# A streaming encoder trunk: the block mask moves from rows of the contraction into a matmul of its own

## The chip, the cores and the metric

One core of a Trainium2 chip runs the whole kernel. The metric is the device time of one execution in microseconds (us); less is better.

## What is computed

One inference step of a two-layer encoder, for one new stream of 512 frames (the prefill, "prompt") and for eight running streams with 16 new frames each (the "samples"), whose past holds 256 frames. All data are float32. A layer is a SwiGLU half step, a token mixer and another SwiGLU half step. The token mixer has a gated linear attention (GLA, 4 heads) and a latent attention (MLA, 8 heads), and the change is in the second. Cut to what matters:

```python
CHUNK, MLA_HEADS, MLA_NOPE, MLA_ROPE, MLA_V = 64, 8, 64, 32, 64

def mla_attend(q_nope, q_pe, q_pos, k_nope, k_pe, v, k_pos):
    s = jnp.einsum('bqhd,bkhd->bhqk', q_nope, k_nope) + jnp.einsum('bqhr,bkr->bhqk', q_pe, k_pe)
    s = s.astype(jnp.float32) * MLA_SCALE
    mask = (k_pos[None, :] // CHUNK) <= (q_pos[:, None] // CHUNK)
    s = jnp.where(mask[None, None], s, -jnp.inf)
    p = jax.nn.softmax(s, axis=-1).astype(v.dtype)
    return jnp.einsum('bhqk,bkhv->bqhv', p, v)
```

A query sees the keys of its own chunk of 64 frames and of all earlier ones. In a block of 128 queries with the keys up to its own end, only one corner is masked: queries 0 to 63 of the block must not see the last 64 keys. The samples need no mask.

## The kernel before

Each engine has its own program, written out by hand, and semaphores order them; `Signal.wait(engine, layer, k)` waits for the k-th sending of a signal in a layer. The activations lie in SBUF with features on partitions and the 640 tokens (512 + 8 x 16) along the free dimension. The weights come in units of 128 x 1024 (`raw`, loaded by SP); ScalarE casts each to its high part `w_hi` (`feed` in the mixer, L483), GpSimd subtracts to get the low part `w_lo` (L442), and TensorE multiplies in three f32r passes (`mm3`, L887 to L889). The attention proper is done with plain f32 matmuls; each of these shows as two records of PE and two weight loads (PEld).

The token mixer of a layer ends with these steps:

- VectorE applies the rotary embedding (`rope`, three instructions, L1751, L1753, L1755) to `kg` and to the eight heads of queries; ScalarE copies the other 64 rows into `q_h`. `q_h` and `k_h` have 128 partitions: 0 to 63 the plain part, 64 to 95 the rotary part, 96 to 127 a mask. ScalarE's queue loads these mask rows in each layer (L726, L727), after it has waited for `o_mm`, since `q_h` and `k_h` lie over buffers of the GLA group. The product of the mask rows adds -1e30 to the masked corner of every head.
- VectorE clears the rows of `kg` beside the rotary part and copies the samples' queries to `q_pe` (L1768 to L1772). TensorE transposes the new latents (L1240) and multiplies `uk_t` (padded with zero rows to 128) with the samples' queries (L1249), ScalarE copies the result to `q_abs`.
- A loop of 40 items over TensorE: 8 samples, then 8 heads x 4 blocks of 128 queries of the prefill. In turn `it` TensorE does the transposes of item `it-3` (L1294), the values of `it-4` (samples L1311, prefill L1321) and the scores of `it` (samples L1268 to L1275, prefill L1282). VectorE takes the maximum of `it` (L1807) and then normalises item `it-1` (L1821); ScalarE does the exponentials (L816) and the copies out of the transposes (L830). A sample's score ends in two matmuls with `q_pe` and 128 rows, of which 32 are not zero.
- The projection with `w_out`.

In all other places the code is the same in both kernels. In the modulation, `ada_select` (L908) uses a stationary of 18 partitions; the gate of GLA (L1023) one of 16.

Of the kernel before, what the change touches and what calls it, by code (L numbers as in the profile page):

```python
# [11 lines left out]
P = 128  # L12
D = 1024
DC = D // P
SEQ, NDEC, DSEQ, PAST = 512, 8, 16, 256
NT = SEQ + NDEC * DSEQ
# [55 lines left out]
def build(nc, xT, cT, lng, bada, fing, selc, wmain, wada, scanm, gk2_in, gains_in, tri_in, bd_in, seqm_in,  # L72
          ident_in, qmask_in, kmask_in, cs_in, ukT, wuv_in, past_kT, past_v, past_pe, s0_in,
          y_out, ckv_out, kpe_out, glap_out, glas_out):
    with ExitStack() as ctx:
# [11 lines left out]
        def new(name, shape, dt=F32):  # L87
            return sb(name, shape, dt)[0]
# [37 lines left out]
        seqm = new("seqm", [P, NDEC])  # L126
        ident = new("ident", [P, P])
        elast = new("elast", [P, NCH + NDEC])
        mx = new("mx", [P, 4])
# [47 lines left out]
        q_abs = in_a("q_abs", [P, KL, NDEC, MH * DSEQ], 21504)  # L177
        uk_t = in_a("uk_t", [P, MH, KL * P], 0)
        p_s = [in_a(f"p_s{i}", [P, 3 * P], 30720 + 1536 * i) for i in range(4)]
# [19 lines left out]
        kg = in_b("kg", [P, NT], 52736)  # L199
        q_h = in_b("q_h", [P, MH, NT], 0)  # L200
        k_h = in_b("k_h", [P, MH, SEQ], 20480)
        cs = in_b("cs", [P, NT], 36864)
# [14 lines left out]
        pv = [sb(f"pv{i}", [P, 2, KL * P], at=a + 2048)[0] for i, a in enumerate(past_at)]  # L217
        pp_t = [sb(f"pp_t{i}", [P, PAST], at=a + 4096)[0] for i, a in enumerate(past_at)]
        q_pe = in_n("q_pe", [P, NDEC, MH * DSEQ], 0, 6)
        o_hi = in_n("o_hi", [P, DC, NT], 0, 0, F32R)  # L220
# [53 lines left out]
        def signal(name, per_layer):  # L274
# [71 lines left out]

        scan_in, cs_ld, mask_in, uk_in, uv_in, kv_st, gla_st, s_in = (
            sem(n) for n in ("scan_in", "cs_ld", "mask_in", "uk_in", "uv_in", "kv_st", "gla_st", "s_in"))
        keys_in = [sem(f"keys_in{i}") for i in range(NPB)]
# [30 lines left out]
        def _(sp):  # L380
# [24 lines left out]
            for dst, src in ((gains, gains_in), (tri, tri_in), (bd, bd_in),  # L405
                             (seqm, seqm_in), (ident, ident_in)):
                sp.dma_start(dst[:], src).then_inc(cst_in, 16)
# [70 lines left out]
        def _(act):  # L478
# [90 lines left out]
            def mix_act(l):  # L569
# [154 lines left out]
                act.dma_start(cs[:], cs_in).then_inc(cs_ld, 16)  # L724
                o_mm.wait(act, l, 5)
                act.dma_start(q_h[96:P, :, :], qmask_in).then_inc(mask_in, 16)  # L726
                act.dma_start(k_h[96:P, :, :], kmask_in).then_inc(mask_in, 16)  # L727
                for h in range(MH):
                    if h % 2 == 0:
                        if h < 4:  # L730
                            feed(U_UQ + h // 2)
                    for s in range(2):
                        if h % 2 and s:
                            act.wait_ge(wslot_free, l * LAYER_U + FFN_U + U_UQ + h // 2 + 5)
                        else:
                            q_mm.wait(act, l, 3 * (h // 2) + 2 * (h % 2) + s)
                        qh_out.send(act.mul(q_h[0:NOPE, h, cols[s]], bank[QBANKS[h][s]][0:NOPE, 0:HALF], MLA_SCALE))
                    if h == 2:
                        kpe_done.wait(act, l, 1)
                        act.dma_start(kpe_out[bass.ds(l, 1)].rearrange("l r n -> (l r) n"), kg[NOPE:96, :])\  # L740
                            .then_inc(kv_st, 16)
                    if h == 7:
                        kpe_copied.send(act.copy(k_h[NOPE:96, :, :], kg[NOPE:96, 0:SEQ].unsqueeze(1)
                                                   .broadcast_to((ROPE, MH, SEQ))))
                def load_keys(i):
                    n = i % NPB
                    if i >= NPB:
                        s_mm.wait(act, l, i - NPB)
                    at = l * NDEC + i
                    for dst, src in ((pk_t[n][:], past_kT[bass.ds(at, 1)].rearrange("a p c n -> (a p) c n")),  # L750
                                     (pp_t[n][:], past_pe[bass.ds(at, 1)].rearrange("a p n -> (a p) n"))):
                        act.dma_start(dst, src).then_inc(keys_in[n], 16)
# [128 lines left out]
        def _(pe):  # L881
# [95 lines left out]
            def mix_pe(l):  # L977
# [265 lines left out]
                pe.wait_ge(uk_in, 16 * l + 16)  # L1243
                pe.wait_ge(mask_in, 32 * l + 32)
                for n in range(4):
                    kh_out.wait(pe, l, 2 * n + 1)
                    c, hh = n // 2, n % 2
                    for h in range(4 * hh, 4 * hh + 4):
                        mm = pe.matmul(bank[(1, 4, 2, 3)[n]][:, (h % 4) * P:(h % 4 + 1) * P],  # L1249
                                       uk_t[:, h, c * P:(c + 1) * P], q_h[:, h, SEQ:NT], start=True, stop=True)  # L1250
                    qa_mm.send(mm)

                def scores(it):
# [7 lines left out]
                    if it < NDEC:  # L1261
# [4 lines left out]
                        for c in range(KL):  # L1266
# [17 lines left out]

# [89 lines left out]
            ada_select(DEPTH * ADA_PRO - 1)  # L1374
            pe.wait_ge(cst_in, 16 * 5)
            stats(0)
# [10 lines left out]
        def _(dve):  # L1387
# [139 lines left out]
            def mix_dve(l):  # L1527
# [350 lines left out]
            ada_bias(DEPTH * ADA_PRO - 1, 1, slice(4 * ADA_PRO - 4, 4 * ADA_PRO))  # L1878
            dve.wait_ge(cst_in, 16 * 5)
            with dve.Fori(0, DEPTH) as l:  # L1880
# [17 lines left out]
def layout(inputs):  # L1898
# [24 lines left out]
    for l in range(DEPTH):  # L1923
        for nm in ("1", "mix", "2"):
            if nm == "mix":
# [19 lines left out]
                uvs.append(uv.transpose(1, 0, 2))  # L1945
                ukts.append(np.pad(ukv[:, :, :NOPE].transpose(2, 1, 0), ((0, P - NOPE), (0, 0), (0, 0))))
                main.append(tiles(f["w_out"][l]))
# [20 lines left out]
    a["pastv"] = ckv.reshape(DEPTH * NDEC, 2, P, KL * P).transpose(0, 2, 1, 3)  # L1968
    a["pastpe"] = np.pad(kpe.reshape(DEPTH * NDEC, PAST, ROPE).transpose(0, 2, 1), ((0, 0), (NOPE, P - 96), (0, 0)))
    a["s0"] = f["state_gla"].reshape(DEPTH, NDEC, 2, P, GV).transpose(0, 2, 3, 1, 4).reshape(2 * DEPTH, P, NDEC, GV)  # L1970
# [7 lines left out]
def shape_constants():  # L1978
# [12 lines left out]
    cs[96:P] = np.concatenate([-np.sin(ang), np.sin(ang)])  # L1991
    tq = np.arange(NT)
    qmask = np.where((tq[None] < SEQ) & (tq[None] % P < CH) & (tq[None] // P == np.arange(32)[:, None]), SHARP, 0.0)
    tk = np.arange(SEQ)
    kmask = (tk[None] % P >= CH) & (tk[None] // P == np.arange(32)[:, None])
    return {
# [3 lines left out]
        "seqm": (i[:, None] // DSEQ == np.arange(NDEC)[None]).astype(one),  # L2000
        "ident": np.eye(P, dtype=one), "cs": cs,
        "qmask": np.ascontiguousarray(np.broadcast_to(qmask[:, None], (32, MH, NT)).astype(one)),
        "kmask": np.ascontiguousarray(np.broadcast_to(kmask[:, None], (32, MH, SEQ)).astype(one)),
    }


_INS = ["xT", "cT", "lng", "bada", "fing", "selc", "wmain", "wada", "scanm", "gk2", "gains", "tri",
        "bd", "seqm", "ident", "qmask", "kmask", "cs", "ukT", "wuv", "pastkT", "pastv", "pastpe", "s0"]

# [25 lines left out]
```

## Time and profile before

| | |
|---|---|
| median of 3 runs | 2980.55 us (2978.17 to 2980.73) |
| the profiled execution | 2978.17 us, span 2976.2 us, mean granted clock 0.967 |
| busy share | PE 94%, PEld 89%, DVE 43%, ACT 32%, POOL 30% |
| mask loads | `q_h` 640 KB and `k_h` 512 KB, once in each layer, 6.9 and 9.3 us to landing |
| `uk_t` loads | 1024 KB in each layer |
| `pp_t` loads | 128 KB, 16 times |

PE is TensorE's matmul row, PEld its weight loads, DVE VectorE, ACT ScalarE, POOL GpSimd, SP the engine that issues the weight loads from memory. PE's row is pipelined: a matmul's record is longer than the step to the next, so starts are to be compared, not durations. The granted clock is a share of 2.4 GHz. "issue" as a releaser means that the profile shows nothing for which the engine waited. "x8" counts records, two for each f32 matmul.

### The profile page before, as it was taken

What the parts mean: (1) busy time and instruction counts of PE and PEld (TensorE: products, weight loads), DVE (VectorE), ACT (ScalarE), POOL (GpSimd) and SP (SyncE); (2) the same over time, 40 slices, a digit from 0 to 9 for tenths busy, and PEclk for the clock granted to TensorE, in tenths of its full rate; (3) what the DMA queues carried; (4) which work ended last, traced back from release to release, by engine and by line L of the source; (5) the groups of instructions that cost most, each with busy time, mean ns of one, the idle gap of its engine ahead of it and who ended that gap; (6) DMA issues with size and microseconds to landing.
All of it is one profiled execution on the core that took longest, in us unless ns stands there. A gap on an engine that the chain in (4) does not pass through costs nothing.

```text
span 2976.2 us, 49155 instructions
## 1 busy us (share of the span) xinstructions
PE 2798.5 (94%) x18292; PEld 2660.1 (89%) x18292; DVE 1293.6 (43%) x2187; ACT 939.3 (32%) x1412; POOL 896.1 (30%) x362
## 2 busy tenths in 40 slices
PE   6899999989879989999989999998997998999997
PEld 4799999989867889999989999998986788999996
DVE  7742342462574353232364334245257535323234
ACT  6541221233344332111243222133334533211112
POOL 0233233343110233333343323334321113333333
PEclk8999999989989989999989999998998998999998
DMA  9533333322141112222224233332213201222223
GB/s 337 193 116 100 127 113 104 108 83 81 47 147 44 43 57 78 66 83 71 71 85 143 98 114 127 100 113 85 76 50 116 87 29 57 71 76 80 78 64 106
DMA packets 81891, 284.71 MB, mean 96 GB/s; under 512 B 9963, under 2 KB 12939, under 8 KB 81099
## 3 DMA queue, kind: packets, MB, share of 16 engines
q1 hardware_dynamic: 71307, 259.35, 26.6%
q10 hardware_dynamic: 10432, 23.27, 2.6%
q8 instruction: 103, 1.69, 0.2%
q14 instruction: 49, 0.40, 0.0%
HBM read 276.12 MB, written 6.46 MB: 95 GB/s over the span
## 4 chain that ended last, share of the span: by engine, by line
PE 88%; DVE 5%; issue 4%; ACT 2%; DMA 1%; ACTq 0%; SPq 0%; DVEq 0%
PE bank L887 24%; PE bank L889 24%; PE bank L888 24%; PE bank L896 5%; PE bank L1321 1%; PE bank L1282 1%; PE bank L908 1%; DVE n_lo L1434 1%; PE bank L1294 1%; DVE r_t L1751 1%; PE bank L1311 1%; DVE q_h L1755 1%; PE bank L1038 1%; PE bank L1040 1%; PE bank L1039 1%
## 5 line engine op out<-in xcount | busy, mean ns | idle before, releaser
L442 POOL TENSOR_TENSOR w_lo<-raw,w_hi 128x1024 fp32r<-128x1024 f32 x340 | 856.1, 2530 | 2064.3 <-ACT w_hi L483 2064.3
L887 PE MATMUL bank<-n_hi,w_hi 128*128 128x320 f32 x3264 | 1020.5, 313 | 56.9 <-DVE n_lo L1434 56.9
L888 PE MATMUL bank<-n_lo,w_hi 128*128 128x320 f32 x3264 | 1015.9, 311 | 0.0
L889 PE MATMUL bank<-n_hi,w_lo 128*128 128x320 f32 x3264 | 1015.6, 311 | 0.0
L887 PEld LDWEIGHTS bank<-n_hi,w_hi 128*128 128x128 f32 x3264 | 619.2, 190 | 66.8 <-DVE n_lo L1434 64.0
L888 PEld LDWEIGHTS bank<-n_lo,w_hi 128*128 128x128 f32 x3264 | 619.8, 190 | 1.9
L889 PEld LDWEIGHTS bank<-n_hi,w_lo 128*128 128x128 f32 x3264 | 619.4, 190 | 0.0
L483 ACT CAST w_hi<-raw 128x1024 fp32r<-128x1024 f32 x340 | 346.0, 1046 | 564.4 <-PE bank L889 511.4
L887 PE MATMUL bank<-h_hi,w_hi 128*128 128x320 f32 x1408 | 435.7, 309 | 0.0
L889 PE MATMUL bank<-h_hi,w_lo 128*128 128x320 f32 x1408 | 435.1, 309 | 0.0
L888 PE MATMUL bank<-h_lo,w_hi 128*128 128x320 f32 x1408 | 435.1, 309 | 0.0
L1500 DVE TENSOR_TENSOR hf<-sil,bank 128x320 f32<-128x320 f32 x176 | 85.8, 487 | 751.3 <-ACT sil L552 750.3
L552 ACT ACTIVATE sil<-bank 128x320 f32<-128x320 f32 x176 | 76.8, 438 | 896.5 <-PE bank L889 896.3
L887 PEld LDWEIGHTS bank<-h_hi,w_hi 128*128 128x128 f32 x1408 | 264.3, 188 | 0.1
L888 PEld LDWEIGHTS bank<-h_lo,w_hi 128*128 128x128 f32 x1408 | 264.3, 188 | 0.0
L889 PEld LDWEIGHTS bank<-h_hi,w_lo 128*128 128x128 f32 x1408 | 264.3, 188 | 0.0
L1506 DVE TENSOR_TENSOR h_lo<-hf,h_hi 128x320 f32 x176 | 232.0, 1318 | 21.6
L1397 DVE TENSOR_TENSOR a_lo<-araw,a_hi 128x1024 fp32r<-128x1024 f32 x144 | 208.6, 1485 | 17.5 <-ACT a_hi L489 16.9
L1463 DVE SCALAR_TENSOR_TENSOR x<-bank,mod_g,x 128x192 f32<-128x192 f32 x112 | 46.8, 418 | 281.7 <-PE bank L889 281.2
L489 ACT CAST a_hi<-araw 128x1024 fp32r<-128x1024 f32 x144 | 145.4, 1048 | 35.2 <-PE bank L896 25.0
L1458 DVE SCALAR_TENSOR_TENSOR x<-bank,mod_g,x 128x320 f32<-128x320 f32 x112 | 61.6, 550 | 212.3 <-PE bank L889 212.3
L896 PE MATMUL bank<-a_hi,c_st 128*128 128x512 f32 x288 | 120.9, 420 | 25.3 <-DVE a_lo L1397 25.3
(238 smaller groups left out, 2775.5 us busy)
## 6 DMA issues: line engine op xcount, KB each, us to landing
raw<-in_wmain SPq DMA_DIRECT2D x340, 512.0 KB, 3.6
araw<-in_wada SPq DMA_DIRECT2D x144, 512.0 KB, 4.9
pk_t<-in_pastkT ACTq DMA_DIRECT2D x16, 256.0 KB, 3.9
pv<-in_pastv ACTq DMA_DIRECT2D x16, 256.0 KB, 4.2
x<-in_xT SPq DMA_DIRECT2D x1, 2560.0 KB, 14.9
y<-y_sb SPq DMA_DIRECT2D x1, 2560.0 KB, 7.5
s_s<-in_s ACTq DMA_DIRECT2D x4, 512.0 KB, 4.1
uk_t<-in_ukT ACTq DMA_DIRECT2D x2, 1024.0 KB, 6.2
```

What stands on the lines that cost most here:

```text
L442: pool.tensor_tensor(w_lo[slot][:], raw[slot % 2][:].rearrange("p (c m) -> p c m", m=P), w_hi[slot][:].bitcast(F32), ALU.subtract).then_in ...
L483: act.copy(w_hi[slot][:], raw[slot % 2][:].rearrange("p (c m) -> p c m", m=P)).then_inc(whi_done, 1)
L489: act.copy(a_hi[s % 4][:], araw[s][:].rearrange("p (c m) -> p c m", m=512)).then_inc(ahi_done, 1)
L552: act.activation(sil[s][:], bank[2 * s][:, 0:HALF], ACT.Silu).then_inc(sil_done, 1)
L887: pe.matmul(out, w_hi[w][:, c, :], r_hi, start=first, stop=False)
L888: pe.matmul(out, w_hi[w][:, c, :], r_lo, start=False, stop=False)
L889: return pe.matmul(out, w_lo[w][:, c, :], r_hi, start=False, stop=last)
L896: mm = pe.matmul(dst[:, :], c_st[:, 2 * k + c, :], w[s][:, c, :], start=(k == 0 and c == 0 and w is a_hi), stop=(k == 3 and c == 1 and w i ...
L1397: dve.tensor_tensor(a_lo[s % 4][:], araw[s][:].rearrange("p (c m) -> p c m", m=512), a_hi[s % 4][:].bitcast(F32), ALU.subtract).then_inc(a ...
L1458: dve.scalar_tensor_tensor(out=x[:, m, cols[0]], in0=y0[:, 0:HALF], scalar=mod_g[:, m, 0:1], in1=x[:, m, cols[0]], op0=ALU.mult, op1=ALU.a ...
L1500: dve.tensor_tensor(hf[s][:], sil[s][:], bank[2 * s + 1][:, 0:HALF], ALU.mult)\
L1506: dve.tensor_tensor(h_lo[:, hid, cols[s]], hf[s][:].unsqueeze(1), h_hi[:, hid, cols[s]].bitcast(F32), ALU.subtract)\
```

## The change

The mask rows leave `q_h` and `k_h`, which shrink to 96 partitions, and with them the two loads and the semaphore `mask_in`. A constant `mrow` (one partition: 64 times -1e30 and 64 times 0, then 64 ones) is loaded once at the start. Behind each prefill score a matmul with a contraction over one row adds the product of both parts of `mrow` to the last 64 keys. Zero rows that only padded go as well: `uk_t` to 64 partitions, `pp_t` and `q_pe` to the 32 rows that are used (partitions 64 to 95), and the two `memset`s on `kg`. The wait for `o_mm` on ScalarE moves behind the first `feed` of the query weights.

```diff
@@ act
                 act.dma_start(cs[:], cs_in).then_inc(cs_ld, 16)
-                o_mm.wait(act, l, 5)
-                act.dma_start(q_h[96:P, :, :], qmask_in).then_inc(mask_in, 16)
-                act.dma_start(k_h[96:P, :, :], kmask_in).then_inc(mask_in, 16)
                 for h in range(MH):
...
+                        if h == 0 and s == 0:
+                            o_mm.wait(act, l, 5)
                         qh_out.send(act.mul(q_h[0:NOPE, h, cols[s]], bank[QBANKS[h][s]][0:NOPE, 0:HALF], MLA_SCALE))
...
-                                     (pp_t[n][:], past_pe[bass.ds(at, 1)].rearrange("a p n -> (a p) n"))):
+                                     (pp_t[n][NOPE:96, :], past_pe[bass.ds(at, 1)].rearrange("a p n -> (a p) n"))):
@@ pe
                 pe.wait_ge(uk_in, 16 * l + 16)
-                pe.wait_ge(mask_in, 32 * l + 32)
...
-                                       uk_t[:, h, c * P:(c + 1) * P], q_h[:, h, SEQ:NT], start=True, stop=True)
+                                       uk_t[:, h, c * P:(c + 1) * P], q_h[0:NOPE, h, SEQ:NT], start=True, stop=True)
...
-                        q = q_pe[:, i, :]
-                        pe.matmul(b[:, 0:PAST], q, pp_t[n][:, :], start=False, stop=True, skip_group_check=True)
-                        s_mm.send(pe.matmul(b[:, PAST:PAST + DSEQ], q, kg[:, new], start=False, stop=True,
+                        q = q_pe[NOPE:96, i, :]
+                        pe.matmul(b[:, 0:PAST], q, pp_t[n][NOPE:96, :], start=False, stop=True, skip_group_check=True)
+                        s_mm.send(pe.matmul(b[:, PAST:PAST + DSEQ], q, kg[NOPE:96, new], start=False, stop=True,
                                             skip_group_check=True))
...
-                        s_mm.send(pe.matmul(b[:, 0:w], q_h[:, h, qt * P:(qt + 1) * P], k_h[:, h, 0:w],
-                                            start=True, stop=True))
+                        pe.matmul(b[:, 0:w], q_h[:, h, qt * P:(qt + 1) * P], k_h[:, h, 0:w], start=True, stop=False,
+                                  skip_group_check=True)
+
+                        s_mm.send(pe.matmul(b[:, w - CH:w], mrow[0:1, 0:P], mrow[0:1, P:P + CH], start=False, stop=True,
+                                            skip_group_check=True))
@@ dve
-                dve.memset(kg[0:32, SEQ:NT], 0.0)
-                dve.memset(kg[96:P, SEQ:NT], 0.0)
-                qh_out.wait(dve, l, 15)
-                dve.wait_ge(mask_in, 32 * l + 32)
-                qpe_out.send(dve.tensor_copy(q_pe[:, :, :].rearrange("p i (h t) -> p h i t", t=DSEQ),
-                                             q_h[:, :, SEQ:NT].rearrange("p h (i t) -> p h i t", t=DSEQ)))
+                qpe_out.send(dve.tensor_copy(q_pe[NOPE:96, :, :].rearrange("p i (h t) -> p h i t", t=DSEQ),
+                                             q_h[NOPE:96, :, SEQ:NT].rearrange("p h (i t) -> p h i t", t=DSEQ)))
@@ layout
+    mrow = np.zeros((1, P + CH), one)
+    mrow[0, :CH] = SHARP
+    mrow[0, P:] = 1.0
```

SP's list of constants at the start gets `mrow` as its sixth load, and the waits for `cst_in` ask for six.

## Rows read from the trace of the kernel before

**Rows 1.** The page, part 4: the chain that ended last, by engine.

```profile
PE 88%; DVE 5%; issue 4%; ACT 2%; DMA 1%; ACTq 0%; SPq 0%; DVEq 0%
```

**Rows 2.** Windows, layer 1: window, length, busy PE PEld DVE ACT POOL, PEclk, DMA.

```profile
895.00:930.00 35.00, 33.15 (x236) 29.90 (x235) 17.13 (x60) 14.02 (x54) 4.61 (x2) 1.00 0.29 88
930.00:985.00 55.00, 51.68 (x300) 32.91 (x298) 28.66 (x87) 27.35 (x86) 0.00 (x0) 1.00 0.00 1
```

**Rows 3.** The chain of waits, one head (start, length, what).

```profile
943.98 1.07 PE bank L1282 x2
...
946.35 0.55 PE bank L1294 x3
...
947.54 0.63 PE bank L1282 x2
...
951.38 1.07 PE bank L1282 x2
```

**Rows 4.** Waits in the prefill part (total, times, longest).

```profile
PE bank L1294 <- DVE p_p L1821: 3.3, 8, 0.7
```

**Rows 5.** Timeline of TensorE around one `sel` group (start, length).

```profile
147.71 0.31 PE L887 MATMUL bank<-n_hi,w_hi 128*128 128x320 f32 x1
...
148.00 0.31 PE L889 MATMUL bank<-n_hi,w_lo 128*128 128x320 f32 x1
148.24 1.05 PE L908 MATMUL bank<-sel,ev 18*128 18x9 f32 x8
149.22 0.41 PE L887 MATMUL bank<-n_hi,w_hi 128*128 128x320 f32 x1
149.48 0.31 PE L888 MATMUL bank<-n_lo,w_hi 128*128 128x320 f32 x1
...
148.24 0.96 PEld L908 LDWEIGHTS bank<-sel,ev 18*128 18x128 f32 x8 [0.19 <-issue]
```

**Rows 6.** The tile `sel`: idle before its weight loads (us, times).

```profile
  issue: 9.3, 35
```

**Rows 7.** Timeline of weight loads at changes of shape.

```profile
715.37 1.91 PEld L1023 LDWEIGHTS bank<-kg,w_gk 16*128 16x128 f32 x8 [0.19 <-issue]
...
943.91 0.30 PEld L1282 LDWEIGHTS bank<-k_h,q_h 128*128 128x128 f32 x2 [0.17 <-issue]
```

**Rows 8.** Timeline of PE, scores of one sample.

```profile
905.39 0.29 PE L1270 MATMUL bank<-ckv,q_abs 128*128 128x16 f32 x2
905.53 0.68 PE L1274 MATMUL bank<-pp_t,q_pe 128*128 128x256 f32 x2
```

**Rows 9.** Timeline of PE around the `uk_t` matmuls.

```profile
887.65 0.44 PE L1240 MATMUL bank<-ident,ckv 128*128 128x128 f32 x2 [3.27 <-DVE v_m L1786]
...
894.15 0.69 PE L1268 MATMUL bank<-pk_t,q_abs 128*128 128x256 f32 x2 [0.87 <-ACT q_abs L788]
```

**Rows 10.** Instructions of VectorE by tile (ns min/median/max).

```profile
L1755 DVE TENSOR_TENSOR q_h<-q_h,r_t x32: 482/483/1834, 856.9 to 2310.8; 32x320 f32<-32x320 f32 x32
...
L1772 DVE COPY q_pe<-q_h x2: 696/1502/2309, 883.1 to 2313.1; 128x1024 f32<-128x1024 f32 x2
```

**Rows 11.** Timeline of VectorE, layer 2, and of GpSimd, layer 1.

```profile
2312.67 0.17 DVE L1768 MEMSET kg<- 32x128 f32 x1
...
2313.08 0.70 DVE L1772 COPY q_pe<-q_h 128x1024 f32<-128x1024 f32 x1
...
882.17 2.68 POOL L442 TENSOR_TENSOR w_lo<-raw,w_hi 128x1024 fp32r<-128x1024 f32 x1 [24.28 <-ACT w_hi L483]
```

**Rows 12.** Timeline of ScalarE.

```profile
849.10 1.05 ACT L483 CAST w_hi<-raw 128x1024 fp32r<-128x1024 f32 x1 [1.55 <-PE bank L889]
```

**Rows 13.** Windows: narrow passes in a row; a pause of PE and what follows.

```profile
780.00:784.40 4.40, 4.40 (x64) 3.59 (x62) 0.49 (x1) 1.36 (x2) 0.00 (x0) 1.00 0.00 0
793.00:797.00 4.00, 0.00 (x0) 0.00 (x0) 2.15 (x5) 3.92 (x9) 0.00 (x0) 0.87 0.00 0
797.00:801.00 4.00, 3.72 (x36) 3.72 (x38) 3.76 (x10) 2.54 (x3) 0.00 (x0) 0.50 0.02 4
```

More of the change, by code:

```diff
@@ L72, in build @@
 def build(nc, xT, cT, lng, bada, fing, selc, wmain, wada, scanm, gk2_in, gains_in, tri_in, bd_in, seqm_in,
-          ident_in, qmask_in, kmask_in, cs_in, ukT, wuv_in, past_kT, past_v, past_pe, s0_in,
+          ident_in, mrow_in, cs_in, ukT, wuv_in, past_kT, past_v, past_pe, s0_in,
           y_out, ckv_out, kpe_out, glap_out, glas_out):
@@ L127, in build @@
         ident = new("ident", [P, P])
+        mrow = new("mrow", [1, P + CH])
         elast = new("elast", [P, NCH + NDEC])
@@ L177, in build @@
         q_abs = in_a("q_abs", [P, KL, NDEC, MH * DSEQ], 21504)
-        uk_t = in_a("uk_t", [P, MH, KL * P], 0)
+        uk_t = in_a("uk_t", [NOPE, MH, KL * P], 0)
         p_s = [in_a(f"p_s{i}", [P, 3 * P], 30720 + 1536 * i) for i in range(4)]
@@ L199, in build @@
         kg = in_b("kg", [P, NT], 52736)
-        q_h = in_b("q_h", [P, MH, NT], 0)
-        k_h = in_b("k_h", [P, MH, SEQ], 20480)
+        q_h = in_b("q_h", [96, MH, NT], 0)
+        k_h = in_b("k_h", [96, MH, SEQ], 20480)
         cs = in_b("cs", [P, NT], 36864)
@@ L217, in build @@
         pv = [sb(f"pv{i}", [P, 2, KL * P], at=a + 2048)[0] for i, a in enumerate(past_at)]
-        pp_t = [sb(f"pp_t{i}", [P, PAST], at=a + 4096)[0] for i, a in enumerate(past_at)]
-        q_pe = in_n("q_pe", [P, NDEC, MH * DSEQ], 0, 6)
+        pp_t = [sb(f"pp_t{i}", [96, PAST], at=a + 4096)[0] for i, a in enumerate(past_at)]
+        q_pe = in_n("q_pe", [96, NDEC, MH * DSEQ], 0, 6)
         o_hi = in_n("o_hi", [P, DC, NT], 0, 0, F32R)
@@ L345, in build @@
         olo = signal("olo", 9)
-        scan_in, cs_ld, mask_in, uk_in, uv_in, kv_st, gla_st, s_in = (
-            sem(n) for n in ("scan_in", "cs_ld", "mask_in", "uk_in", "uv_in", "kv_st", "gla_st", "s_in"))
+        scan_in, cs_ld, uk_in, uv_in, kv_st, gla_st, s_in = (
+            sem(n) for n in ("scan_in", "cs_ld", "uk_in", "uv_in", "kv_st", "gla_st", "s_in"))
         keys_in = [sem(f"keys_in{i}") for i in range(NPB)]
@@ L405, in _ @@
             for dst, src in ((gains, gains_in), (tri, tri_in), (bd, bd_in),
-                             (seqm, seqm_in), (ident, ident_in)):
+                             (seqm, seqm_in), (ident, ident_in), (mrow, mrow_in)):
                 sp.dma_start(dst[:], src).then_inc(cst_in, 16)
@@ L1374, in _ @@
             ada_select(DEPTH * ADA_PRO - 1)
-            pe.wait_ge(cst_in, 16 * 5)
+            pe.wait_ge(cst_in, 16 * 6)
             stats(0)
@@ L1878, in _ @@
             ada_bias(DEPTH * ADA_PRO - 1, 1, slice(4 * ADA_PRO - 4, 4 * ADA_PRO))
-            dve.wait_ge(cst_in, 16 * 5)
+            dve.wait_ge(cst_in, 16 * 6)
             with dve.Fori(0, DEPTH) as l:
@@ L1945, in layout @@
                 uvs.append(uv.transpose(1, 0, 2))
-                ukts.append(np.pad(ukv[:, :, :NOPE].transpose(2, 1, 0), ((0, P - NOPE), (0, 0), (0, 0))))
+                ukts.append(ukv[:, :, :NOPE].transpose(2, 1, 0))
                 main.append(tiles(f["w_out"][l]))
@@ L1968, in layout @@
     a["pastv"] = ckv.reshape(DEPTH * NDEC, 2, P, KL * P).transpose(0, 2, 1, 3)
-    a["pastpe"] = np.pad(kpe.reshape(DEPTH * NDEC, PAST, ROPE).transpose(0, 2, 1), ((0, 0), (NOPE, P - 96), (0, 0)))
+    a["pastpe"] = kpe.reshape(DEPTH * NDEC, PAST, ROPE).transpose(0, 2, 1)
     a["s0"] = f["state_gla"].reshape(DEPTH, NDEC, 2, P, GV).transpose(0, 2, 3, 1, 4).reshape(2 * DEPTH, P, NDEC, GV)
@@ L1991, in shape_constants @@
     cs[96:P] = np.concatenate([-np.sin(ang), np.sin(ang)])
[L1992 to L1995, printed above, removed]
+    mrow = np.zeros((1, P + CH), one)
+    mrow[0, :CH] = SHARP
+    mrow[0, P:] = 1.0
     return {
@@ L2000, in shape_constants @@
         "seqm": (i[:, None] // DSEQ == np.arange(NDEC)[None]).astype(one),
-        "ident": np.eye(P, dtype=one), "cs": cs,
-        "qmask": np.ascontiguousarray(np.broadcast_to(qmask[:, None], (32, MH, NT)).astype(one)),
-        "kmask": np.ascontiguousarray(np.broadcast_to(kmask[:, None], (32, MH, SEQ)).astype(one)),
+        "ident": np.eye(P, dtype=one), "mrow": mrow, "cs": cs,
     }
 _INS = ["xT", "cT", "lng", "bada", "fing", "selc", "wmain", "wada", "scanm", "gk2", "gains", "tri",
-        "bd", "seqm", "ident", "qmask", "kmask", "cs", "ukT", "wuv", "pastkT", "pastv", "pastpe", "s0"]
+        "bd", "seqm", "ident", "mrow", "cs", "ukT", "wuv", "pastkT", "pastv", "pastpe", "s0"]
 def kernel(**inputs):
```

## The prediction

> **What bounds the kernel now.** I read the page first. The chain that ended last lies 88% on PE [rows 1], so time is to be had or lost where PE works without a gap; what another engine does matters only where PE waits for it. The table by stage comes next. The change touches the token mixer, which runs once in each of two layers. Its attention has two stretches, the sample part (35 us) and the prefill part (55 us), and in both PE is busy about 94% of the time at full clock [rows 2], and no DMA of note in the second; layer 2 looks the same.
>
> Then the chain inside the prefill part, to see what a step of it waits for. One head is four score matmuls of 128, 256, 384 and 512 keys, and the 512-wide ones follow at 943.98 and 951.38, so a head takes 7.40 us [rows 3]. Of these the chain leaves PE once: after the 512-wide scores it goes through VectorE (maximum, reciprocal, normalisation) back to the transposes at 946.35. From there to the next 512-wide scores it is PE alone. The waits of the whole part say how long PE really stands at that place: 3.3 us in 8 waits, the longest 0.7 us at the tail, so seven waits hold 2.6 us in a layer [rows 4]. That is all the slack PE has there.
>
> **The added mask matmuls.** Before, the mask cost nothing on PE: it lay in rows 96 to 127 of a contraction that streams the same columns with 128 rows as with 96. Now each prefill score, 8 heads times 4 query blocks times 2 layers = 64, gets a second f32 matmul with one row of contraction, 128 stationary columns and 64 moving ones. No row of before has K=1. The nearest is the `sel` matmul of the modulation (K=18, 9 columns, eight passes in a row) amid K=128 matmuls. Steady passes there start 0.145 apart (two steps are 0.29); L889 starts at 148.00, the eight passes at 148.24, and the second pass behind them at 149.48 where it would have been at 148.29 [rows 5]. Eight passes cost 1.19 us. Inside the group a pass starts every (1.05 - 0.25)/7 = 0.114 us, so a group of two (an f32 matmul is two records) costs 1.19 - 6 x 0.114 = 0.51. For 64 columns in place of 9 I add 55 x 0.86 ns = 0.05 to the second pass alone, since the first is shorter than the step anyway; 0.86 ns is (1.07 - 0.63)/2 over the 256 columns between the score widths [rows 3]. That makes **0.55 us** each.
>
> Of this, most is not the work but the change of shape: the weight load stood idle 0.19 us ahead of the K=18 group [rows 5], while the K=128 matmul of 16 columns, just as narrow, is entered with no gap [rows 8]. The same happens where the 64-column stationary of the values gives way to the 128-column one of the scores, 0.17 us, and ahead of the K=16 matmul of L1023, 0.19 us [rows 7]. I read it as a drain of the array at each change between narrow and full tiles, once on the way in and once out. The Trainium skill (TensorEngine Tiling (Array Packing), Tiling Modes) says that a change of tiling mode drains TensorE; the trace agrees, with 0.19 and 0.17 us.
>
> Bounds of the price: below, the K=128 matmul of 16 columns, which takes 0.14 us from 905.39 to 905.53 [rows 8], plus 48 x 0.86 ns in the one pass that shows = 0.18; above, all the idle that stands ahead of the `sel` groups, 9.3/35 = 0.27 us [rows 6], the whole step of 0.26 behind one (149.22 to 149.48 [rows 5]) and two passes at 0.114: 0.76. I take 0.55, since the K=18 group is nearest in kind. A smaller price comes from the Trainium skill (TensorEngine Tiling (Array Packing), Performance Considerations): about 60 cycles per matmul, one column lasting as long as 60. As an estimate from that page this is 0.05 us for two passes, and the masks would add 3 us in all.
>
> Sum: 64 x 0.55 = 35.2. What can be hidden is the wait for VectorE: scores become ready later, but PE reaches the waiting transposes later still (the mask of the next scores is in between), so the 2.6 us per layer go, 5.2 in two. Once that cover is used up, every mask counts in full. **+30.0 us.**
>
> **The narrowed contractions.** The score matmuls go from K=128 to 96, which I cost at nothing: the K=18 load of 128 columns runs at the same 0.11 step as any, and duration goes by columns. The sample scores end in two `q_pe` matmuls which now have K=32 at partition 64: the same work with a change of shape in front and behind. PE has no gap in this stretch (at 905.39 and 905.53 the pairs follow each other with no wait shown [rows 8]). From the K=18 group [rows 5]: entry 0.09 (148.24 - 148.00 - 0.15), exit 0.07 (its last pass starts at 148.24 + 1.05 - 0.25 = 149.04, the next at 149.22, which is 0.18 less the step of 0.114), and up to 0.11 of weight load that no longer hides; 0.16 to 0.27, taken 0.25, times 16 samples = **+4.0 us**. The 32 `uk_t` matmuls of a layer go to K=64 together; PE waits for VectorE before them (3.27) and for ScalarE after them (0.87) [rows 9], so the two changes are mostly covered; what moves the copies of `q_abs` is the entry: 0.15 x 2 = **+0.3 us**.
>
> **What VectorE loses.** Two `memset`s of `kg`, from 2312.67 to the copy at 2313.08 [rows 11]: 0.41 us in a layer, on the chain through the ropes to the transposes of L1240. In layer 2 it is gained. In layer 1 the copy of `q_pe` behind them takes 2.31 us in place of 0.70 [rows 10], since it starts while GpSimd's subtraction runs from 882.17 to 884.85 and ends just after it [rows 11]; starting 0.4 sooner it would wait for the same end. So **-0.4 us** in all, between 0 and -0.8. The copy itself goes to 32 partitions with the same 1024 elements each: no gain. Its removed waits (`qh_out`, `mask_in`) were met.
>
> **What is moved or no longer loaded.** Both mask loads a layer (32 partitions x 8 x 640 and x 512 floats, 1.2 MB), half of `uk_t` and three quarters of `pp_t` go. They ran in the shadow: PE is never shown waiting for any. ScalarE's queue loses their two issues, but the cast behind them stood until 849.10 for PE's L889 [rows 12]. The moved `o_mm` wait now lies behind that cast and is long met by then, so neither the cast nor the GpSimd subtraction and the weight load of SP behind it start sooner. SP issues one more load of 768 bytes at the start, under 0.5 us of its queue; its weight loads there wait for VectorE. All 0.
>
> **Sum.** 30.0 + 4.0 + 0.3 - 0.4 = +33.9. The profiled execution took 2978.17 us (span 2976.2), so 3012.1; the median of the runs is 2.4 above it: **3014.5 us**, 1.1% slower. A measurement of this kernel tells about 0.2% (6 us) from no change.
>
> **Rivals.**
> *No drain for a narrow contraction* (0.09). Then a mask is 0.18 and nothing is added to the samples: 64 x 0.18 = 11.5, less 16 x 0.18 = 2.9 hidden (one mask of each head falls into the wait), less 0.4: +8.2, 2989. For it: the K=18 row could owe its delay to its own waits. Against: L1023 (K=16) and the change from values to scores have it too [rows 7].
> *A narrow matmul is nearly free* (0.04). Streaming alone: 2 x 64 x 0.86 ns = 0.11, x 48 that are not hidden = 5.3 less 0.4: +5, 2985, within 0.2%. The 60 cycles per matmul of the Trainium skill (TensorEngine Tiling (Array Packing), Performance Considerations) come near to this.
> *The clock falls* (0.04). Narrow tiles leave PE standing for a third of the part. The stretch behind a pause of PE shows clock 0.50, that is 1.2 GHz in place of 2.4 [rows 13]. If half of the prefill part ran so, 26 us a layer would come on top: 3066. Against: 64 narrow passes of 32 columns in a row kept the clock at 1.00 [rows 13].
> *Faster* (0.03). VectorE's rope chain collides with GpSimd: one of its instructions lasts 1.83 where 0.48 is usual, and the copy 2.31 where 0.70 is the least [rows 10]; three such hits a layer at 1.35 to 1.61 are some 4.5 us. If the cast, free of the `o_mm` wait, ran earlier, GpSimd's subtraction would be over before the ropes: -9. It decides only if a mask costs under 0.05 us; then 2971. Against: the cast waits for PE, not for `o_mm` [rows 12].
>
> **How the numbers follow.** The forecast has 0.80. Its own range takes a mask from 0.40 to the upper bound: 25.6 less 5.2 plus 3 gives 3004, and 64 x 0.76 = 48.6 less 5.2 plus 8 for the samples gives 3032. To leave out no more than 2 in 10, I reach down to the rival without drain and leave out the last of the upper bound: 2988 to 3029. Slower is 0.80 + 0.09 + 0.04, less 0.04 because the drainless rival lies only 2 us above the threshold: 0.89. Same is 0.04 + 0.03, faster 0.03 + 0.01.
>
> **What would show it.** L1282's companion on its own line, 128 records, start to start with the transposes behind it about 0.5 us more than now; idle "issue" of about 0.2 us ahead of its weight load and of the next transposes'; a head of about 9.2 us (7.40 + 4 x 0.55 - 2.6/7); no more wait of PE L1294 for VectorE; a sample 0.25 longer than now; clock 1.00 in both parts; the rest of the span unchanged within 1 us. If the head stays under 8.2 us, the drain is wrong; if the clock shows less than 1.00, the third rival holds.

## The result, and the profile after

The changed kernel takes 3027.65 us in the median of 4 runs (3026.95 to 3030.24), before beside it 2980.34; the ratio is 1.0166, with a 95% interval of 1.0152 to 1.018. Slower was right; the size was not: +47.3 us against a forecast of +33.9, and by the ratio just above the upper end of the range (3029/2980.55 = 1.0163). The profiled execution of after is one of 3033 us, some 5 us above its median.

The chain still lies on PE, with 89% where it was 88% [rows 1] (the page, part 4).

The chain of waits through one head, columns as in [rows 3]. L1281 is the score, L1284 the mask, L1296 the transposes, L1323 the values:

```profile
973.01 0.26 PE bank L1296
...
974.29 1.06 PE bank L1281 x2
975.34 0.36 PE bank L1284 x2
975.70 0.37 PE bank L1296 x2
...
977.21 0.48 PE bank L1296 x3
...
983.12 1.05 PE bank L1281 x2
```

And of the chain before, the single transpose and the values ahead of a 512-wide score:

```profile
950.25 0.11 PE bank L1294
950.36 1.02 PE bank L1321 x8
```

From one 512-wide score to the next it is 983.12 - 974.29 = 8.83 us, where it was 7.40 [rows 3]. Each mask stands in the chain with 0.36, and nothing but PE is left in this head: the eight waits for VectorE of [rows 4] are down to two in the whole part (the waits of PE, 945 to 1015 us):

```profile
PE bank L1296 <- DVE p_p L1819: 0.9, 2, 0.6
```

The weight loads (timeline) stand idle ahead of most loads at which the shape changes, as in [rows 7], the mask's included:

```profile
974.22 0.30 PEld L1281 LDWEIGHTS bank<-k_h,q_h 96*128 96x128 f32 x2 [0.17 <-issue]
...
978.83 0.29 PEld L1284 LDWEIGHTS bank<-mrow 1*128 1x128 f32 x2 [0.33 <-issue]
```

A sample: the transposes, one group in each turn of the loop (timeline of PE):

```profile
920.24 0.55 PE L1296 MATMUL bank<-ident,p_s 128*128 128x128 f32 x3
...
924.03 0.55 PE L1296 MATMUL bank<-ident,p_s 128*128 128x128 f32 x3
```

3.79 us from turn to turn, and in the kernel before (its timeline, the same item):

```profile
906.19 0.53 PE L1294 MATMUL bank<-ident,p_s 128*128 128x128 f32 x3
909.77 0.53 PE L1294 MATMUL bank<-ident,p_s 128*128 128x128 f32 x3
```

3.58, so +0.21. Up to here all is near the forecast: 8 heads x 1.43 and 8 samples x 0.21 are 13.1 us a layer, 26 in two. The rest is in another view, the windows of after (columns as in [rows 2]):

```profile
892.00:896.00 4.00, 4.00 (x21) 4.00 (x20) 3.19 (x3) 1.63 (x4) 1.35 (x1) 0.50 0.39 133
...
916.00:920.00 4.00, 4.00 (x22) 3.84 (x22) 0.42 (x2) 0.78 (x5) 0.00 (x0) 0.74 0.20 74
920.00:944.00 24.00, 22.70 (x160) 19.72 (x158) 11.34 (x40) 8.24 (x32) 0.00 (x0) 1.00 0.11 34
944.00:948.00 4.00, 3.93 (x15) 2.35 (x15) 0.85 (x3) 0.97 (x4) 0.00 (x0) 0.67 0.00 0
948.00:952.00 4.00, 4.00 (x35) 3.82 (x34) 0.78 (x3) 0.56 (x2) 0.00 (x0) 0.50 0.00 0
952.00:956.00 4.00, 4.00 (x27) 2.63 (x24) 0.96 (x3) 0.99 (x2) 0.00 (x0) 0.97 0.02 4
956.00:1010.00 54.00, 53.70 (x280) 33.29 (x279) 25.06 (x77) 24.77 (x79) 0.00 (x0) 1.00 0.00 1
```

The granted clock stands at 0.50, that is 1.2 GHz in place of 2.4, for over 20 us from the `uk_t` group through the first samples, and for some 7 us more where the samples end; layer 2 shows the same. PE is busy nearly all that while, which is why its busy share (94% before and after) shows nothing. What PE did there (timeline):

```profile
890.08 0.44 PE L1240 MATMUL bank<-ident,ckv 128*128 128x128 f32 x2 [3.39 <-DVE v_m L1784]
890.45 6.93 PE L1248 MATMUL bank<-q_h,uk_t 64*128 64x128 f32 x32
898.24 1.22 PE L1267 MATMUL bank<-pk_t,q_abs 128*128 128x256 f32 x2 [0.87 <-ACT q_abs L788]
...
944.07 0.40 PE L1323 MATMUL bank<-pt_p,v_m 128*64 128x128 f32 x2 [1.37 <-DVE o_lat L1823]
...
948.68 3.70 PE L1341 MATMUL bank<-o_lat,w_uv 128*64 128x128 f32 x32
```

The K=64 group takes 6.93 us where the K=128 one took 5.37 (timeline of before, below), a sample's first score pair 1.22 where it took 0.69 [rows 9]. Both stretches begin behind a pause of PE, 3.39 and 1.37 us, and before had both pauses too. There the clock fell behind the first one in one layer alone, and was back within 4 us (the group, then windows of before):

```profile
887.92 5.37 PE L1249 MATMUL bank<-q_h,uk_t 128*128 128x128 f32 x32
...
888.00:892.00 4.00, 4.00 (x23) 4.00 (x23) 3.96 (x6) 2.18 (x4) 2.19 (x1) 0.57 0.46 138
892.00:896.00 4.00, 3.13 (x23) 2.79 (x22) 0.23 (x2) 3.06 (x4) 1.07 (x1) 1.00 0.27 108
926.00:930.00 4.00, 2.48 (x16) 1.62 (x14) 2.36 (x7) 1.87 (x6) 0.00 (x0) 1.00 0.00 0
```

From the start of the `uk_t` group to the start of the last run of values of the prefill (14 records), before takes 97.0 and 95.4 us in its two layers and after 123.6 in both: 54.8 of the 56.8 us between the two spans. 26 of them are the price at full clock; the other 29 are put down to the clock, and by the same price some 21 of the +47.3 between the medians, which belong to shorter executions.

### The profile page after: what moved, and what is told of

It is laid out like the page before. It is cut to its first block, busy times and chain, and to the rows that moved or that the text cites. A ratio compares the mean times of both kernels' runs of the same rounds, so it can differ in the third digit from the quotient of the medians.

```text
span 3033.0 us, 49402 instructions
## 1 busy us (share of the span) xinstructions
PE 2862.6 (94%) x18420; PEld 2705.0 (89%) x18420; DVE 1289.5 (43%) x2183; ACT 940.5 (31%) x1412; POOL 895.4 (30%) x362
## 4 chain that ended last, share of the span: by engine, by line
PE 89%; DVE 5%; issue 3%; ACT 1%; DMA 1%; ACTq 0%; SPq 0%; DVEq 0%
PE bank L887 24%; PE bank L888 24%; PE bank L889 24%; PE bank L896 4%; PE bank L1281 1%; PE bank L1323 1%; PE bank L908 1%; PE bank L1296 1%; PE bank L1267 1%; PE bank L1313 1%; DVE n_lo L1436 1%; DVE r_t L1753 1%; PE bank L1284 1%; DVE q_h L1757 1%; PE bank L1038 1%
```

## The experiments

The theory, called R in the expectations: PE's pauses, which are in both kernels, let the clock fall, and behind them the narrowed matmuls do not bring it back as the wide ones did; the masks, samples and the drain at each change of shape make up the rest. The rivals: the narrow matmuls cost their excess by themselves, whatever PE did before them, or the masks alone make all of it.

Names and medians (us), each against before run beside it (2979.5 to 2980.2):

| | edit | median | ratio, 95% interval |
|---|---|---|---|
| e1 | after, `uk_t` on 96 rows | 3014.5 | 1.0122, 1.0105 to 1.0138 |
| e2 | after, `q_pe` and keys on 96 rows | 3011.5 | 1.0104, 1.0087 to 1.0121 |
| e3 | after, both | 3007.6 | 1.0088, 1.0071 to 1.0104 |
| e4 | both, `mrow` on 128 rows | 2994.9 | 1.0045, 1.0033 to 1.0057 |
| e5 | before, `uk_t` on 64 rows | 2989.0 | 1.0035, 1.0021 to 1.0050 |
| e6 | before, `q_pe` on 32 rows | 2990.4 | 1.0027, 1.0015 to 1.0039 |
| e7 | e3 without masks | 2982.0 | 1.0011, 1.0001 to 1.0021 |
| e8 | before, values on 128 columns | 2973.3 | 0.9978, 0.9968 to 0.9987 |
| e9 | e5, first pause filled | 2980.6 | 1.0002, 0.9993 to 1.0011 |
| e10 | after, first pause filled | 3028.6 | 1.0153, 1.0138 to 1.0169 |
| e11 | e10, more filling behind the second pause | 3022.9 | 1.0141, 1.0126 to 1.0157 |
| e12 | before, values of even heads on 128 columns | 2977.7 | 0.9991, 0.9982 to 1.0000 |
| e13 | e1, second pause filled | 3013.8 | 1.0122, 1.0104 to 1.0140 |
| e14 | after, both pauses filled | 3015.8 | 1.0112, 1.0096 to 1.0127 |

**The parts of the change, put back one by one.** e1, e2 and e3 widen contractions of the changed kernel again (the rows that are added hold the rotary part or zeros):

```diff
-                                       uk_t[:, h, c * P:(c + 1) * P], q_h[0:NOPE, h, SEQ:NT], start=True, stop=True)
+                                       uk_t[:, h, c * P:(c + 1) * P], q_h[:, h, SEQ:NT], start=True, stop=True)
```

> The changed kernel with uk_t padded back to 96 rows, so that these 32 matmuls a layer run on a full tile; q_pe and the mask stay narrow. Theory R (matmuls with few rows of contraction do not keep TensorE's clock up; the K=64 group let it stay at 0.50 and the sample part inherited it): the group is back near 3.6 to 5.2 us from 6.3 to 6.9, the first samples run at clock 1.00, and 20 to 26 us of the 47 come back: +21 to +27 us over before. Rival P (the clock rises or not by the pause of TensorE ahead of the group, whatever the rows): the pause is the same, so +42 to +50 us. Rival S (the samples' own K=32 matmuls hold the clock down): the group recovers but the samples stay slow: +38 to +45 us.

> The changed kernel with q_pe, pp_t and kg back at 96 rows (zeros beside the 32); uk_t stays at 64 rows. Theory R: the K=64 group still ends at clock 0.50, the samples lose their two drains each (16 x 0.2 = 3 us) and may climb back sooner: +25 to +44 us, with the K=64 group still 6 to 7 us long. Rival S: the samples run at 1.00 soon after their start, +20 to +25 us. Rival P: +44.

> The changed kernel with uk_t and q_pe both at 96 rows: only the mask matmul (K=1) is narrow. A head takes 8.84 us as in the changed kernel against 7.40, 16 heads: +19 to +24 us, the clock 1.00 through the samples (theories R and S). Rival P: +40 or more, since a pause alone would hold the clock down.

Of the three only e2 (+31 over before) fell into the range that the theory gave. e1 gives back 13 us and not 20 to 26, by its timeline from the clock: the group takes 3.74 and 5.37 us, the samples run at 1.00, and only the fall at their end stays (the `uv` matmuls 3.73 and 3.74). Here pauses of the same length can be compared. Behind 3.39 us the K=64 group of after stays at 0.50 and the K=96 group of e1 is back at 1.00 within 4 us; behind 1.31 us after falls (its layer 2, group 6.32 us) and e1 does not:

```profile
889.38 0.44 PE L1240 MATMUL bank<-ident,ckv 128*128 128x128 f32 x2 [1.31 <-DVE v_m L1784]
889.65 3.74 PE L1248 MATMUL bank<-q_h,uk_t 96*128 96x128 f32 x32
```

e2 gives back 16, more than 16 x 0.2 can be: in its layer 1 the samples ran at 1.00 as well. But there PE paused only 0.37 us ahead of the transposes of L1240, so that layer does not tell the width from the shorter pause.

e3 is 20 below after (27 over before, where 19 to 24 were expected), and in its layer 2 the samples stood at 0.50 for some 20 us though neither they nor the group ahead of them were narrow. What was new there is the pause: 3.40 us ahead of the samples, where before has 0.87 [rows 9] (timeline of PE and windows of e3):

```profile
2335.49 0.79 PE L1267 MATMUL bank<-pk_t,q_abs 128*128 128x256 f32 x1 [3.40 <-DVE cn_t L1791]
```

```profile
2333.00:2335.00 2.00, 0.00 (x0) 0.00 (x0) 1.97 (x3) 2.00 (x4) 0.47 (x1) 0.75 0.37 82
...
2351.00:2353.00 2.00, 2.00 (x11) 1.91 (x11) 1.23 (x5) 0.93 (x5) 0.00 (x0) 0.50 0.03 8
```

So a narrow matmul is not a condition of such a fall. Behind a pause of 3.40 us samples with 96 and 128 rows do not bring the clock back for 20 us either; what did bring it back within 4 us is the group of 32 matmuls, where it had 96 or 128 rows. The pause came from VectorE, whose `o_lo` pair ahead of `cn_t` took 3.19 us there and 1.64 in the same place of before.

**The mask's shape.** e4 gives `mrow` 127 more rows of zeros, so that the mask matmul is as deep as the transposes behind it:

> As the one before, and the mask matmul too on a full tile: mrow has 128 partitions, 127 of them zero. Nothing changes tile for the mask. If the price of a mask is two drains (0.09 + 0.07 and the loads that no longer hide), it falls from 0.51 to about 0.2 us and a head to about 7.7: +4 to +9 us over before. If the price is the second matmul itself, whatever its rows: +19 to +24.

The chain of e4, from one 512-wide score to the next:

```profile
971.23 1.05 PE bank L1281 x2
972.28 0.18 PE bank L1284 x2
...
979.15 1.06 PE bank L1281 x2
```

A mask of 128 rows stands in the chain with 0.18 in place of 0.36, a head takes 7.92 in place of 8.83, and the kernel 2994.9 in place of 3007.6. 0.18 was the forecast's lower bound and the price of the rival without a drain: what lies between the two is the change of shape. The Trainium skill (TensorEngine Tiling (Array Packing), Tiling Modes) says that a change of the tiling mode drains the engine; 8.83 against 7.92 us agrees with it. The expected +4 to +9 was missed all the same, with +14.7: the head accounts for 16 x 0.52 = 8.3, and where the samples end the clock fell in both layers of e4 too, although its masks have 128 rows.

**One part alone, on the kernel before.** e5 narrows `uk_t` only, e6 `q_pe`, `pp_t` and `kg` (and leaves out the two `memset`s):

> The kernel before with one part of the change alone: uk_t at 64 rows (K=64 for its 32 matmuls a layer). Theory R (a group with half the rows does not lift a clock that a pause of TensorE has let fall): in before the clock stood at 0.57 in the layer-1 group and was back ahead of the samples; now it stays at 0.50 through the first samples of that layer, and perhaps of the other: +10 to +26 us. Rival P (rows do not matter, only the pause): within 1 us of before.

> The kernel before with q_pe, pp_t and kg at 32 rows alone, and the two memsets gone. Two changes of tile shape per sample at 0.2 us in all: 16 x 0.2 = 3.2, less 0.4 for the memsets: +2 to +5 us, clock 1.00 through the samples. Rival S (K=32 holds the clock down): +15 or more.

e5, timeline of PE and windows:

```profile
887.87 0.44 PE L1240 MATMUL bank<-ident,ckv 128*128 128x128 f32 x2 [3.29 <-DVE v_m L1786]
888.24 6.95 PE L1249 MATMUL bank<-q_h,uk_t 64*128 64x128 f32 x32
...
898.66 1.20 PE L1274 MATMUL bank<-pp_t,q_pe 128*128 128x256 f32 x2
```

```profile
888.00:892.00 4.00, 4.00 (x21) 3.83 (x21) 4.00 (x5) 2.23 (x5) 2.36 (x1) 0.57 0.54 154
892.00:900.00 8.00, 7.11 (x28) 6.28 (x27) 0.65 (x3) 3.46 (x5) 3.17 (x2) 0.50 0.18 61
900.00:908.00 8.00, 8.00 (x27) 6.92 (x27) 2.00 (x8) 1.64 (x8) 1.49 (x1) 0.50 0.60 180
908.00:916.00 8.00, 8.00 (x58) 7.61 (x57) 3.84 (x16) 3.56 (x15) 0.00 (x0) 0.94 0.33 101
```

The same pause as before (3.27 [rows 9]) and the same fall to 0.57; but behind the K=64 group, which ends at 895.2, the clock does not come back for 14 us, through scores that are all K=128; a pair that took 0.68 [rows 8] takes 1.20 there. Half the rows in one group of 32 matmuls, whose work is hardly longer than before, costs 9.5 us by the medians, just under the expected 10 to 26. e6 is dearer by 8 (ratio) to 11 us (medians), where 2 to 5 were expected: in layer 1 of its profile the samples ran at 1.00, in layer 2 at 0.50 for some 17 us, behind a pause of 0.87. Its seven executions lie between 2982.6 and 2993.0.

**No mask.** e7 is e3 without the mask matmuls, so queries 0 to 63 of a block see 64 keys too many:

> The changed kernel with uk_t and q_pe at 96 rows and the mask matmul left out: nothing masks the corner, so the attention of the prefill is without its mask. A head takes 7.40 us as in before. If the second fall of the clock (where the samples end) comes from the mask matmuls, it is gone: within 2 us of before, -2 to +2. If it comes from 96 rows in place of 128 or from what else moved, it stays: +3 to +10.

A head takes 7.40 again, so the 1.43 are the mask's and the step from 128 to 96 rows costs nothing at full clock. Its ten executions come in groups, five at 2979 to 2980, two at 2984 to 2985, three at 2990. The profile is of one at 2990, and it shows what that group has: PE waited 3.23 us for `cn_t` in layer 2, as in e3, and the samples behind it ran at 0.50 for some 20 us; in layer 1 the clock fell for some 3 us where the samples end. From the group to the last values layer 2 took 11.5 us longer than in before, 2.4 of them the longer pause. No matmul in either place has fewer than 96 rows. e3 less e7 prices all masks at 25.6 us, of which 2 x 8 x 1.43 = 23; how often each of the two falls is in that difference is not known.

**The pauses filled.** If PE's pause is a condition, matmuls that nobody reads should take the fall away. e9 is e5 with twelve of them ahead of the transposes of L1240, into a bank that the group overwrites:

```diff
+                kh_out.wait(pe, l, 1)
+                for r in range(12):
+                    pe.matmul(bank[1][:, 0:P], ident[:], ident[:], start=True, stop=True)
                 vm_out.wait(pe, l, 0)
```

> The kernel before with the K=64 uk_t group alone (the kernel of e5, 2989.0 us), and in the 3.3 us pause of PE ahead of the transposes of L1240 twelve K=128 matmuls of 128 columns (ident by ident, f32, about 3.5 us at full clock) into bank 1, whose result the group overwrites. They leave nothing out. Theory R (the clock falls because PE pauses and the K=64 group behind the pause does not bring it back): with the pause filled the clock stays at 1.00 through the group and the samples, the group lasts about 3.6 to 4 us, and the time is that of before, 2979 to 2982. Rival A (a K=64 group costs the 9 us by itself, whatever PE did ahead of it): 2989 or more, with 0.50 behind the group as in e5.

```profile
885.00:891.00 6.00, 4.57 (x33) 4.05 (x32) 5.81 (x10) 5.48 (x9) 2.71 (x2) 1.00 0.58 188
891.00:895.00 4.00, 3.91 (x34) 3.64 (x32) 2.63 (x5) 1.81 (x4) 0.79 (x1) 1.00 0.47 161
895.00:903.00 8.00, 7.12 (x44) 6.52 (x45) 3.70 (x12) 4.71 (x15) 4.66 (x2) 1.00 0.30 84
...
891.08 3.83 PE L1252 MATMUL bank<-q_h,uk_t 64*128 64x128 f32 x32
```

(Windows of e9: the filling, the group, the first samples; timeline of the group.) The clock stays at 1.00, the K=64 group takes 3.8 us in place of 6.9, and the kernel is level with before. So the 9 us of e5 are the clock's, and the pause is a condition of them. On the changed kernel itself it went otherwise:

> The changed kernel with the same twelve filling matmuls ahead of the transposes of L1240. Theory R: the first fall (clock 0.50 from the uk_t group through the samples) goes in both layers, the second, where the samples end, stays: from 3027.6 to 3000 to 3006, as much as the fall through the samples is worth (first scores to uv 36.2 + 8 x 0.2 in place of 50.5, and the group 3.9 in place of 6.6: 2 x 15 us). Rival A: within 3 us of 3027.6.

> e10 and, in the pause of 1.4 us of PE for DVE's o_lat at the end of the samples, five more such matmuls (about 1.45 us) between the wait for ol_out 6 and that for ol_out 7. Theory R: the second fall goes too, the uv group lasts 1.95 in place of 3.67 and the values and scores beside it are at full clock: 5 to 10 us less than e10, so 2993 to 3000, and what is left over before (about 14 to 20 us) is the masks at 0.36 in the chain less the 0.6 hidden in a head, and 16 x 0.2. Rival (the second fall comes from the mask matmuls themselves, not from the pause): as e10 within 2 us, uv 3.67.

e10 did not move (3028.6), against the theory's 3000 to 3006. Its group is at full clock; the fall comes one pause later in both layers, in layer 1 behind the 0.87 us for `q_abs` (windows of e10; the 0.83 holds an earlier fall, behind a pause of 2.01 us, that was over ahead of the group):

```profile
884.00:894.00 10.00, 9.75 (x64) 8.86 (x64) 7.00 (x11) 5.80 (x10) 2.37 (x1) 0.83 0.51 157
894.00:912.00 18.00, 17.38 (x54) 14.90 (x55) 3.56 (x15) 5.13 (x17) 4.66 (x2) 0.51 0.30 92
```

In the profile of e11, whose program is the same up to there, the samples ran at 1.00. And e11 missed its mark (3022.9, against 2993 to 3000): PE's second pause lies ahead of the first values of the prefill, the filling came 5 us behind it, at 938.5, and the clock was down by then (windows of e11, the pause and what follows):

```profile
932.00:934.00 2.00, 0.64 (x5) 0.36 (x4) 1.31 (x4) 1.04 (x3) 0.00 (x0) 1.00 0.00 0
934.00:938.40 4.40, 4.40 (x15) 2.83 (x15) 0.85 (x3) 0.94 (x3) 0.00 (x0) 0.52 0.00 0
```

So five such matmuls went where the pause is, in e13 on top of e1 and in e14 on top of e10:

```diff
+                        if h == 0:
+                            ol_out.wait(pe, l, 6)
+                            for r in range(5):
+                                pe.matmul(bank[1][:, 0:P], ident[:], ident[:], start=True, stop=True)
                         sg.wait(pe, l, w)
```

> The kernel of e1 (the changed kernel with uk_t on 96 rows, 3014.5 us, whose one fall of the clock stands where the samples end) with five filling matmuls, K=128, 128 columns, about 1.45 us, ahead of the first values of the prefill, where PE waits 1.4 us for DVE's o_lat; e11 had put them behind that pause, ahead of the uv group, where the clock was down already. Theory R (a pause of PE lets the clock fall, and narrow work behind it does not bring it back): the clock stays at 1.00, the uv group lasts 1.95 in place of 3.67, uv start to last values gets 2 to 4 us shorter in each layer and the stretch ahead of it 1 to 2: 3003 to 3009. Rival (the masks at the start of the prefill let it fall, with no pause ahead of them): 3014 to 3017, uv 3.67.

> The changed kernel with the twelve filling matmuls of e10 and the five of e13. Theory R: at its best both falls are gone and the time is 2999 to 3008; e10 and e11 had the fall through the samples in one profile and not in the other, and an earlier fall at the collision of VectorE with GpSimd ahead of the fill in both, so the median may lie at 3008 to 3020. Rival: within 3 us of e10's 3028.6.

e13, timeline:

```profile
935.61 1.28 PE L1324 MATMUL bank<-ident 128*128 128x128 f32 x10
937.04 0.43 PE L1327 MATMUL bank<-pt_p,v_m 128*64 128x128 f32 x2 [0.16 <-DVE o_lat L1827]
...
940.23 2.02 PE L1345 MATMUL bank<-o_lat,w_uv 128*64 128x128 f32 x32
```

With 0.16 us of the pause left, the second fall is gone, masks and all, in both layers of both profiles (clock 1.00 there); `uv` takes 2.02 in place of 3.70. Over all profiles, counting each layer for one: with masks and the pause of 1.4 to 1.5 us the clock fell there in 13 of 14, with masks and the pause filled in none of 4, without masks in 1 of 14 (e7). So the pause is a condition of that fall, and the masks make it nearly sure.

The median of e13 is that of e1 all the same (the forecast was 3003 to 3009): in its profile the samples of layer 1 ran at 0.50 for some 17 us, which they did not in e1's; its executions spread from 3007.6 to 3022.0. Its layer 2, at full clock from the first samples on, took 109.5 us from the group's start to the last values, 12.5 more than layer 1 of before, whose group was as long (5.37): the full-clock price, here measured in one piece. e14 is 12 us below after, as expected of it, and its samples fell in both layers, behind 0.86 and 1.27 us. Of the layers that came to the samples at full clock behind a pause of 0.86 to 0.91 us, 5 of the 11 with K=32 samples fell and none of the 13 with wide ones.

**Fewer changes of shape in the kernel before.** If narrow tiles cost a drain, so does the 64-column stationary of the values. e8 gives all values the 128 columns of their pair of heads (the odd head then overwrites the even one's 64 rows, so the output of the even heads is not theirs); e12 does so for the even heads only, and the odd head's narrow values overwrite the surplus rows, so nothing is lost (the edit of e12):

```diff
-                        mm = pe.matmul(bank[(4, 1)[hp % 2]][r0:r0 + MV, qt * P:(qt + 1) * P],
-                                       v_m[:, k, h * MV:(h + 1) * MV], pt_p[it % 3][:, k, :], start=(k == 0), stop=(k == qt))
+                        mm = pe.matmul(bank[(4, 1)[hp % 2]][r0:P, qt * P:(qt + 1) * P],
+                                       v_m[:, k, h * MV:(hp + 1) * P], pt_p[it % 3][:, k, :], start=(k == 0), stop=(k == qt))
```

> The kernel before with the values of the prefill on a 128-column stationary: v_m of both heads of a pair, so the rows of the other head are overwritten with products that are not its own. The work in columns streamed is the same, but the tile shape no longer changes between transposes, values and scores. If a change of shape costs 0.1 to 0.15 us each as the idle of 0.17 us ahead of the weight loads says, three of four items of a head gain some 0.2 to 0.25 us: a head of 6.7 to 6.9 us in place of 7.40, -8 to -12 us in all. If the idle is only the semaphore wait, within 1 us of before.

> The kernel before; the prefill values of the even heads take the 128 columns of the pair in v_m as stationary (64 before), and the odd head's values, 64 columns as before, overwrite rows 64 to 127 behind them. Nothing is left out. In e8 all 64 items did so and came to 2973.3 (-6.3 us). Theory D (a change between the narrow and the full tile drains the array): half of the items lose it, about -3 us: 2975 to 2978. Rival (the gain of e8 came from elsewhere, or VectorE takes it back): 2979 to 2981.

The chain of e8:

```profile
957.62 0.89 PE bank L1321 x8
958.51 0.87 PE bank L1282 x2
959.41 0.70 DVE mx L1807
```

The 512-wide score steps in 0.87 where it took 1.07 [rows 3], and the eight values ahead of it in 0.89 where they took 1.02, so entering the scores costs 0.20 and entering the values 0.13; but VectorE and ScalarE now stand in the chain and take much of it back. e8 is 6 us below before (8 to 12 were expected), e12 2.5. By its interval, which reaches to 1.0000, e12 is hardly told from before, and it is the one of the two that computes all that before does.

## Why the prediction missed

- **The mask's price, 0.55 us:** the mechanism was right and the size nearly. A mask stands with 0.36 in the chain, and the single transpose behind it with 0.26 where it was 0.11 in before's chain: 0.51. e4 (0.18 without the change of shape, with 0.11 for the transpose) shows that 0.33 of it is the change of shape.
- **What hides of it:** more than thought. Four times 0.51 is 2.04, the head grew by 1.43: 0.6 is hidden, not 0.37. The wait for VectorE accounts for 0.37. The other 0.2 lies behind it: the three transposes on which PE started again took 0.55 [rows 3], and now, with no wait but a mask ahead, 0.48, where four others grew by 0.14 (0.44 to 0.58). Masks at full clock cost 2 x 8 x 1.43 = 23 us, not 30.
- **The samples' +0.25:** 0.21 measured, 3.4 us in all against 4.0.
- **`uk_t` at K=64, costed at +0.3:** this step failed. The 32 matmuls are hardly longer as work (3.83 us with the pause filled, 3.74 with 96 or 128 rows at full clock), so the cost as the prediction meant it, a drain, was small (it took 0.15 for an entry that it has at 0.09 for the samples, which moves the sum by 0.1). But alone they cost 9 us (e5), since with them the clock does not come back behind PE's pause. The pause itself was in [rows 9] and its effect on the clock in [rows 13].
- **Clock 1.00 in both parts:** wrong in both, for over 20 us and for some 7; this is the term that the sum put at nothing, and it comes to some 21 us, as what is left of +47.3 behind the other terms. The clock rival was put in the wrong place: it looked at the heads of the prefill, where PE hardly rests, and there the clock is indeed 1.00 from 956 us on. The place is behind the pauses that were there already. The row brought against it, 64 narrow passes at 1.00 [rows 13], had no pause ahead of them, and they are narrow in columns only (128 rows, timeline of L1070).
- **The `memset`s (-0.4) and the moved wait and loads (0):** too small to be told in any run by themselves; outside the stretch from the `uk_t` group to the last values the two spans differ by 2 us.

The sum as measured: 23 + 3.4 = 26 at full clock (forecast 34), and some 21 for the clock (forecast 0). That +47 still lies near the range is luck: a size taken too large covered part of a term left out. The Trainium skill (TensorE: Matmul & The Clock Gate, HAM oscillation — how this bites in real kernels) tells of kernels in which PE's waits send the clock back to half again and again; the trace agrees, with 0.50 behind 3.39 us. Here it also fell behind 1.37 us with masks around it, and the half clock outlasted the waits by 7 to over 20 us of busy PE.

Not settled: why the same program falls behind a pause of the same 0.87 us in one execution and not in the next (e10 against e11), what makes VectorE's `o_lo` twice as long in some (e3, e7), and so how much of the changed kernel's clock loss each narrow width has. e5 and e9 settle it for `uk_t` alone, e1 and e13 for the second fall in their profiles, not in their medians. No run has the clock of the changed kernel at 1.00 throughout, so the 21 us are not measured in one piece.

## What to carry to other kernels

Before narrowing a matmul to the rows that are not zero, look for a pause of PE ahead of it and read the granted clock there: rows of zeros cost no time here, while the narrow group behind a pause cost 9 us. Look at the pauses for themselves too: one of 3.2 us ahead of samples with 96 and 128 rows made a layer 11.5 us longer (e7). A one-row matmul amid full ones costs 0.5 us, two thirds of it for the change of shape; if it must be, pad it to the shape of its neighbours. And price each change of shape on the path, also those that are there already (0.20 us for an entry into the scores, 0.13 into the values).

## What the runs showed of the hardware

- A stretch at 1.2 GHz went on for 13 us (e5, from 896.1) with PE busy on K=128 matmuls, and for some 20 us of samples with 96 and 128 rows (e3, layer 2).
- A pause of 0.87 us was enough for a fall ahead of K=32 samples (e6, e10); before had the same pause without one [rows 9].
- Executions of a kernel whose clock falls now and then spread: e7 by 11 us, e3 by 12, e13 by 14, where before has 3 to 7.
